# Constant products on TensorE in three gaps between the output projection and the experts

## The chip, the cores and the metric

The kernel runs on one core of a Trainium2 chip. The metric is the device time of one execution, in microseconds (us). An engine's names below are PE (TensorE), DVE (VectorE), ACT (ScalarE), POOL (GpSimd) and SP (SyncE, which only issues DMAs here).

## The reference

One inference step of a one-layer streaming encoder, in f32, over 528 prompt rows (16 meta tokens and 512 frames) and 128 sample rows (8 streams of 16). Cut to what matters:

```python
def layer_tail(x, yc, ya, gc, ga, w_branch, w_out, ln1_g, ln1_b, w_group, b_group, w_router, b_router, w_gate_up, w_down, ln2_g, ln2_b):
    merged = jax.nn.sigmoid(gc) * (yc @ w_branch[0]) + jax.nn.sigmoid(ga) * (ya @ w_branch[1])
    h = layer_norm(ALPHA * x + merged @ w_out, ln1_g, ln1_b)
    Bn, L, D = h.shape
    f = hier_moe(h.reshape(Bn * L, D), w_group, b_group, w_router, b_router, w_gate_up, w_down).reshape(Bn, L, D)
    return layer_norm(ALPHA * h + f, ln2_g, ln2_b)

def hier_moe(x, w_group, b_group, w_router, b_router, w_gate_up, w_down):
    p_group = jax.nn.softmax((x @ w_group + b_group).astype(jnp.float32), axis=-1)
    p_g, g_idx = lax.top_k(p_group, 1)
    ...
    top_vals, top_idx = lax.top_k(jnp.take_along_axis(logits_e, in_group, axis=1), TOP_K_INNER)
    ...
    out, _ = lax.scan(expert_step, jnp.zeros_like(x), (w_gate_up, w_down, gates.T.astype(x.dtype)))
    return out
```

Ahead of `layer_tail` stand a projection of 8 x 1024 columns, a short convolution and a differential attention. Each token is routed to one group of 4 and to two of its 8 experts; there are 32 experts with 1024 x 512 and 256 x 1024 weights.

## The kernel before

The kernel is four blocks that follow each other, and each block ends in a barrier of all engines: `project_and_attend` (projection, attention and the two branch products, to about 778 us), `route` (to about 891 us), `run_experts` (to about 1227 us) and `combine`. Within a block every engine has a program of its own, in the order in which it is written, and the engines meet through semaphores.

`route` works on 640 tokens in `TB` = 5 tiles of 128. On PE, tile by tile, `out_rows` multiplies with `w_out`, `turn_h` transposes the normalised rows and `router` multiplies them with the router's 36 columns (L1071). Behind the last `router` stand two steps. The first waits for `both_ready`, DVE's 0/1 table of the experts chosen, and counts the choices per expert (L1087, L1088). From the counts DVE works out a slot for each choice, and, for each of ten groups of 128 choices, the two factors `place` and `of_block` (half of the latter on POOL); the second step on PE (L1095) multiplies these ten pairs into the table of tokens by block, and `table_done` lets DVE turn it into `choice` and `token`. With that DVE's part of the block ends.

`run_experts` goes through 32 blocks of up to 128 rows. For each, POOL gathers rows of h by `token` (L1382), PE transposes them (L1416), multiplies (`gate_up` L1426 to L1428, `down` L1447 to L1449), and POOL scatters the result. No semaphore tells POOL that `token` is written: it relies on the barrier between the blocks. The weights come through two buffers; SP issues the next load when DVE has split the one before (L1367). ACT and DVE split each weight into a high and a low part, so that a product becomes three.

PE's arrival at the barrier is a drain behind its last instruction of the block that adds to the barrier's gather semaphore; POOL waits until all four others have added, and then releases them.

Of the kernel before, what the change touches and what calls it, by code (L numbers as in the profile page):

```python
# [32 lines left out]
P = 128  # L33
# [29 lines left out]
C_ID, C_SPREAD, C_MASK, C_UPPER = 0, 128, 384, 640  # L63
# [27 lines left out]
def wait(eng, sem, value):  # L91

    if not isinstance(value, int) or value > 0:
        eng.wait_ge(sem, value)
# [848 lines left out]
def route(nc, d, keep):  # L943

    with ExitStack() as ctx:
# [3 lines left out]
        m_hi, m_lo, const, h = keep["x_hi"], keep["x_lo"], keep["const"], keep["h"]  # L949
        weights, eid = keep["weights"], keep["eid"]  # L950
        ident = const[:, C_ID:C_ID + P]
# [33 lines left out]
        bank = [[pb(f"rbank{a}{b}") for b in range(2)] for a in range(2)]  # L985
# [56 lines left out]
        @block.tensor  # L1042
        def _(pe):
            def out_rows(b):

                wait(pe, taken, b - 1)
                for k in range(KT):
                    pe.wait_ge(split_lo, k + 1)
                    rows = slice(P * b, P * (b + 1))
                    for strip in range(2):  # L1050
                        out, cols = bank[b % 2][strip][:], slice(512 * strip, 512 * (strip + 1))
                        pe.matmul(out, m_hi[:, k, rows], w_hi[:, k, cols], start=(k == 0), stop=False)
                        pe.matmul(out, m_hi[:, k, rows], w_lo[:, k, cols], start=False, stop=False)
                        last = pe.matmul(out, m_lo[:, k, rows], w_hi[:, k, cols], start=False, stop=(k == KT - 1))  # L1054
                last.then_inc(out_done, 1)

            def turn_h(b):
                pe.wait_ge(h_ready, b + 1)

                wait(pe, h_taken, 2 * b)  # L1060
                for k in range(KT):
                    last = pe.transpose(bank_h[k // 4][:, P * (k % 4):P * (k % 4 + 1)], h[:, b, P * k:P * (k + 1)], ident)
                    if k % 4 == 3:
                        last.then_inc(h_turned, 1)

            def router(b):
                pe.wait_ge(h_taken, 2 * b + 2)
                if b == 0:
                    pe.wait_ge(small_in, SMALL)
                for k in range(KT):  # L1070
                    last = pe.matmul(tile_logits(b, 1)[:, 0, 0:36], hT[:, k, :], w_router[:, k, :], start=(k == 0), stop=(k == KT - 1))  # L1071
                last.then_inc(logits_done, 1)

            for b in range(TB):
                out_rows(b)
                if b > 1:
                    router(b - 2)
                if b > 0:
                    turn_h(b - 1)
            router(TB - 2)  # L1080
            turn_h(TB - 1)
            router(TB - 1)

            pe.wait_ge(both_ready, 2)
            pe.wait_ge(consts_done, 1)
            flat = both[:].rearrange("p b e -> p (b e)")
            pe.matmul(bank_c[:, 0:EXPERTS * TB], const[:, C_UPPER:C_UPPER + P], flat, start=True, stop=True)  # L1087
            last = pe.matmul(bank_c[:, 256:256 + EXPERTS * TB], ones[:], flat, start=True, stop=True)  # L1088
            last.then_inc(counted, 1)

            for c in range(2 * TB):
                pe.wait_ge(placed, c + 1)
                if c % 2 == 0:
                    pe.wait_ge(blocks_placed, c // 2 + 1)
                last = pe.matmul(bank_h[0][:, 0:BLOCKS], place[:, c, :], of_block[:, c, :], start=(c == 0), stop=(c == 2 * TB - 1))  # L1095
            last.then_inc(table_done, 1)

        @block.scalar
        def _(act):
            for k in range(KT):  # L1100
                act.wait_ge(w_loaded[k], 16)
                act.copy(w_hi[:, k], w_raw[k]).then_inc(split_hi, 1)
            act.wait_ge(consts_done, 1)
            for b in range(TB):
                center(act, pre[:, b % 2, :], pre[:, b % 2, :], mv, scratch, eps, b + 1, (var_ready, root_done))
                for half in range(2):
                    act.wait_ge(h_turned, 2 * b + half + 1)

                    wait(act, logits_done, b)
                    act.copy(hT[:, 4 * half:4 * half + 4, :], bank_h[half][:].rearrange("p (k c) -> p k c", k=4)).then_inc(h_taken, 1)  # L1110

            up_raw, down_raw, (up_hi, _), (down_hi, _) = keep["up_raw"][0], keep["down_raw"][0], keep["up_parts"], keep["down_parts"]
            act.wait_ge(out_done, TB)
            act.wait_ge(keep["up_in"][0], 16)
            for x in range(4):
                act.copy(up_hi[:, 2 * x:2 * x + 2, :], up_raw[:, 2 * x:2 * x + 2, :]).then_inc(keep["up_hi_done"], 1)
            act.wait_ge(keep["down_in"][0], 16)
            for x in range(2):
                act.copy(down_hi[:, 0, x, :], down_raw[:, x, :]).then_inc(keep["down_hi_done"], 1)
            act.wait_ge(shifted_ready, 2)  # L1120
            act.activation(expd[:], shifted[:], ACT.Exp).then_inc(exp_ready, 1)
# [546 lines left out]
def program(nc, d):  # L1668
    with ExitStack() as ctx:
# [22 lines left out]
        with nc.sbuf_tensor("first_up", [P, KT, 512], F32) as up, nc.sbuf_tensor("first_down", [P, 2, D], F32) as down, \  # L1692
                nc.sbuf_tensor("w_hi_space", [P, KT * D], F32R) as w_hi, nc.sbuf_tensor("w_lo_space", [P, KT * D], F32R) as w_lo:

            keep["up_raw"] = [up, x_place("second_up", [P, KT, 512], F32, 0)]
            keep["down_raw"] = [down, x_place("second_down", [P, 2, D], F32, KT * 512)]
            keep["rows"] = x_place("rows", [P, 2, D], F32, KT * 512 + 2 * D)
            keep["y_rows"] = x_place("y_rows", [P, 2, D], F32, KT * 512 + 4 * D)

            keep["w_hi_space"], keep["w_lo_space"] = w_hi, w_lo  # L1700
            keep["up_parts"] = [t[:, 0:KT * 512].rearrange("p (k n) -> p k n", n=512) for t in (w_hi, w_lo)]
            keep["down_parts"] = [t[:, KT * 512:KT * D].rearrange("p (a n) -> p a n", n=D).rearrange("p (b a) n -> p b a n", b=2) for t in (w_hi, w_lo)]
            route(nc, d, keep)
            run_experts(nc, d, keep)
# [25 lines left out]
```

## Time and profile before

| | |
|---|---|
| median of three runs | 1269.34 us (1265.46 to 1271.0) |
| the profiled execution's own time | 1266.94 us |
| its span | 1265.1 us |
| PE busy | 1156.5 us, 91% of the span |
| DVE busy | 734.0 us, 58% |
| ACT busy | 604.1 us, 48% |
| POOL busy | 101.9 us, 8% |
| mean granted clock of PE | 0.961 of 2.4 GHz |

The span runs from the first to the last instruction that the profile holds; the device time has a little around it (1266.94 against 1265.1). A share of busy time is a mean over the four blocks. PE is busy nearly throughout, apart from the stretch around 860 to 895 us, in which the change lies, and one around 1216 to 1227 us. The granted clock is given as a share of 2.4 GHz: 1.00 is 2.4 GHz, 0.50 is 1.2 GHz. A plain f32 product stands in the trace as two records of a weight load and two of a multiply, so eight router products are "x16".

### The profile page before, as it was taken

The numbers are of one execution on the slowest core, as the hardware profiler recorded it, in microseconds if no ns is written. First come the engines' busy times: TensorE is split into PE (matmuls) and PEld (weight loads), VectorE is DVE, ScalarE is ACT, GpSimd is POOL, SyncE is SP. The second block draws the span as 40 slices with busy tenths as digits, with TensorE's granted clock in tenths as the row PEclk, the third lists the DMA queues.
The fourth block names the chain that finished last, engine by engine and source line by source line (L and its number), as shares of the span: only waits on it lengthen the run. The fifth ranks groups of instructions, "written<-read, shape, count | busy, mean of one in ns | idle before, by whom it ended". The sixth has DMA issues, their size and how long they took to land. (4 is left out here: it accounts for less than half of the span.)

```text
span 1265.1 us, 20156 instructions
## 1 busy us (share of the span) xinstructions
PE 1156.5 (91%) x7032; PEld 1010.4 (80%) x7032; DVE 734.0 (58%) x1276; ACT 604.1 (48%) x1006; POOL 101.9 (8%) x96
## 2 busy tenths in 40 slices
PE   5999999999999999999989998992699999999955
PEld 5999989899898998989878897872588787777732
DVE  3325265352643526345365555548699999999926
ACT  3233344433344243443466433212488888888812
POOL 2000000000000000000000000004222111211102
PEclk8999999999999999999989998995799999999978
DMA  6532425233152432515322244515399999999724
GB/s 173 153 94 72 132 60 158 71 101 107 54 160 69 125 93 60 158 56 150 98 57 82 82 135 171 191 78 210 122 365 352 338 353 350 373 356 361 273 73 187
DMA packets 194987, 210.37 MB, mean 166 GB/s; under 512 B 14323, under 2 KB 141811, under 8 KB 194949
## 3 DMA queue, kind: packets, MB, share of 16 engines
q1 hardware_dynamic: 171680, 188.07, 45.5%
q0 software_dynamic: 9664, 11.11, 2.6%
q10 hardware_dynamic: 13604, 10.69, 2.6%
q8 instruction: 22, 0.36, 0.1%
q14 instruction: 17, 0.13, 0.0%
HBM read 200.19 MB, written 32.71 MB: 184 GB/s over the span
## 5 line engine op out<-in xcount | busy, mean ns | idle before, releaser
L317 PE MATMUL bank_u<-x_hi,w_hi 128*128 128x320 f32 (+1 forms) x1024 | 323.8, 316 | 0.4 <-ACT hist_T L523 0.4
L318 PE MATMUL bank_u<-x_lo,w_hi 128*128 128x320 f32 (+1 forms) x1024 | 319.3, 312 | 0.0
L319 PE MATMUL bank_u<-x_hi,w_lo 128*128 128x320 f32 (+1 forms) x1024 | 318.7, 311 | 0.0
L317 PEld LDWEIGHTS bank_u<-x_hi,w_hi 128*128 128x128 f32 x1024 | 193.3, 189 | 8.6 <-issue 6.5
L319 PEld LDWEIGHTS bank_u<-x_hi,w_lo 128*128 128x128 f32 x1024 | 193.3, 189 | 0.0
L318 PEld LDWEIGHTS bank_u<-x_lo,w_hi 128*128 128x128 f32 x1024 | 193.2, 189 | 0.0
L708 DVE TENSOR_TENSOR w_lo<-w_raw,w_hi 128x1024 fp32r<-128x1024 f32 x80 | 97.8, 1222 | 156.2 <-ACT w_hi L512 155.6
L1426 PE MATMUL bank_g<-w_hi_space,xT_hi 128*128 128x512 f32 x256 | 103.0, 402 | 0.0
L1428 PE MATMUL bank_g<-w_hi_space,xT_lo 128*128 128x512 f32 x256 | 100.2, 391 | 0.0
L512 ACT CAST w_hi<-w_raw 128x1024 fp32r<-128x1024 f32 x80 | 83.5, 1043 | 34.7 <-issue 14.4
L1427 PE MATMUL bank_g<-w_lo_space,xT_hi 128*128 128x512 f32 x256 | 100.0, 391 | 0.0
L576 ACT ACTIVATE prob<-bank_s,neg_max 128x512 f32<-128x512 f32 (+4 forms) x80 | 45.7, 571 | 89.3 <-DVE neg_max L776 89.1
L1527 DVE TENSOR_TENSOR w_lo_space<-second_up,w_hi_space 128x1024 fp32r<-128x1024 f32 x64 | 75.5, 1219 | 5.6 <-ACT w_hi_space L1474 5.2
L1527 DVE TENSOR_TENSOR w_lo_space<-first_up,w_hi_space 128x1024 fp32r<-128x1024 f32 x60 | 70.6, 1219 | 2.3 <-ACT w_hi_space L1474 2.3
L1127 POOL MEMSET rows<- 128x2048 f32 x1 | 1.8, 1805 | 835.6 <-PE rbank L1054 835.6
L1474 ACT CAST w_hi_space<-second_up 128x1024 fp32r<-128x1024 f32 x64 | 64.4, 1059 | 7.2 <-DMA second_up<-in_w_gate_up 3.9
L1474 ACT CAST w_hi_space<-first_up 128x1024 fp32r<-128x1024 f32 x60 | 59.9, 1050 | 4.1 <-DMA first_up<-in_w_gate_up 4.0
L1428 PEld LDWEIGHTS bank_g<-w_hi_space,xT_lo 128*128 128x128 f32 x256 | 48.2, 188 | 10.5
L1426 PEld LDWEIGHTS bank_g<-w_hi_space,xT_hi 128*128 128x128 f32 x256 | 48.4, 189 | 9.2
L1427 PEld LDWEIGHTS bank_g<-w_lo_space,xT_hi 128*128 128x128 f32 x256 | 48.4, 189 | 9.2
L1388 POOL DMA_INDIRECT y_choice<-y_rows,choice x32 | 32.5, 1015 | 238.9 <-ACT y_rows L1492 184.2
L1447 PE MATMUL bank_d<-w_hi_space,aT_hi 128*128 128x512 f32 x128 | 49.9, 390 | 1.6 <-DVE aT_lo L1551 1.6
(319 smaller groups left out, 2179.5 us busy)
## 6 DMA issues: line engine op xcount, KB each, us to landing
w_raw<-in_w_in SPq DMA_DIRECT2D x64, 512.0 KB, 4.0
first_up<-in_w_gate_up SPq DMA_DIRECT2D x16, 2048.0 KB, 12.3
second_up<-in_w_gate_up SPq DMA_DIRECT2D x16, 2048.0 KB, 12.0
first_down<-in_w_down SPq DMA_DIRECT2D x16, 1024.0 KB, 10.7
second_down<-in_w_down SPq DMA_DIRECT2D x16, 1024.0 KB, 10.8
k_cache<-in_cache_k SPq DMA_DIRECT2D x16, 512.0 KB
v_cache<-in_cache_v SPq DMA_DIRECT2D x16, 512.0 KB
w_raw<-in_w_branch SPq DMA_DIRECT2D x16, 512.0 KB, 4.3
```

Of the source, the lines that this page charges most:

```text
L317: pe.matmul(out, w_hi[:, u % 2, k, :], x_hi[:, k, cols], start=(k == 0), stop=False)
L318: pe.matmul(out, w_hi[:, u % 2, k, :], x_lo[:, k, cols], start=False, stop=False)
L319: last = pe.matmul(out, w_lo[:, u % 2, k, :], x_hi[:, k, cols], start=False, stop=(k == KT - 1))
L512: act.copy(w_hi[:, u % 2], w_raw[:, u % 2]).then_inc(s["split_hi"], 1)
L576: act.activation(prob[:, m, 0:w], bank_s[m][:, 0:w], ACT.Exp, bias=neg_max[:, m:m + 1], scale=SCALE, accum_out=row_sum[:, m:m + 1]).then_i ...
L708: v.tensor_tensor(w_lo[:, u % 2], w_raw[:, u % 2], w_hi[:, u % 2].bitcast(F32), ALU.subtract).then_inc(s["split_lo"], 1)
L1426: pe.matmul(bank_g[par][:], xT_hi[:, par, k, :], up_hi[:, k, :], start=(k == 0), stop=False)
L1427: pe.matmul(bank_g[par][:], xT_hi[:, par, k, :], up_lo[:, k, :], start=False, stop=False)
L1428: last = pe.matmul(bank_g[par][:], xT_lo[:, par, k, :], up_hi[:, k, :], start=False, stop=(k == KT - 1))
L1447: pe.matmul(bank_d[:, cols], aT_hi[:, k, :], down_hi[:, par, k, cols], start=(k == 0), stop=False)
L1474: act.copy(up_hi[:, 2 * x:2 * x + 2, :], up_raw[par][:, 2 * x:2 * x + 2, :]).then_inc(up_hi_done, 1)
L1527: v.tensor_tensor(up_lo[:, s, :], up_raw[par][:, s, :], up_hi[:, s, :].bitcast(F32), ALU.subtract).then_inc(up_lo_done, 1)
```

## The change

PE gets 60 products of two constant matrices (the upper triangle and the identity, 128 x 128 each, plain f32) behind the last `router`, 50 behind the counts, and 60 behind the table. They write the same 128 columns of a PSUM bank (`rbank11`) that is not read any more. None of them waits for anything.

```diff
             router(TB - 2)
             turn_h(TB - 1)
             router(TB - 1)
 
+            def keep_warm(n):
+
+                for _ in range(n):
+                    pe.matmul(bank[1][1][:, 0:P], const[:, C_UPPER:C_UPPER + P], ident, start=True, stop=True)
+
+            keep_warm(60)
             pe.wait_ge(both_ready, 2)
             pe.wait_ge(consts_done, 1)
             flat = both[:].rearrange("p b e -> p (b e)")
...
             last.then_inc(counted, 1)
 
+            keep_warm(50)
             for c in range(2 * TB):
                 pe.wait_ge(placed, c + 1)
...
             last.then_inc(table_done, 1)
+            keep_warm(60)
```

How PE's instructions stand at the end of `route`, before (-) and after (+); the line numbers behind the change are 6 to 8 higher, `bank_c` takes the counts and `bank_h` the table:

```order
 L1062 MATMUL bank_h<-const_sb,yc 128x128 x8
 L1071 MATMUL bank_c<-w_router_sb,ya 128x36 x8
-L1087 MATMUL bank_c<-both,const_sb 128x160
-L1088 MATMUL bank_c<-both,ones 128x160
-L1095 MATMUL bank_h<-of_block,place 128x41 x10
+L1087 MATMUL rbank<-const_sb 128x128 x60
+L1093 MATMUL bank_c<-both,const_sb 128x160
+L1094 MATMUL bank_c<-both,ones 128x160
+L1087 MATMUL rbank<-const_sb 128x128 x50
+L1102 MATMUL bank_h<-of_block,place 128x41 x10
+L1087 MATMUL rbank<-const_sb 128x128 x60
 L945 UNCONDITIONAL_BRANCH
```

The last 60 stand ahead of L945, the end of the block on PE. On POOL, whose rows are the same before and after but for the line numbers, the block's end and the first gathers stand so (after):

```order
L1149 TENSOR_SCALAR of_block<-column,block_f,choice_id 128x41 x4
L1144 TENSOR_TENSOR w_lo_space<-first_down,w_hi_space 128x1024 [waits down_hi_done]
L945 UNCONDITIONAL_BRANCH
L1385 UNCONDITIONAL_BRANCH [waits barrier_Pool_Activation_PE_DVE_SP_gather]
L1390 DMA rows<-h_rows,token 128x1024 x2
```

The first two gathers (L1390, L1382 before) wait for the barrier's gather side and for nothing else. Nothing moved on POOL; what is new is what PE has to end before it adds to that semaphore.

## Rows read from the trace of the kernel before

**Rows 1.** The page's first line.

```profile
span 1265.1 us, 20156 instructions
```

**Rows 2.** Stretches: time, busy by engine, granted clock, DMA share, GB/s.

```profile
776.00:781.00 5.00, 0.00 (x0) 0.00 (x0) 3.13 (x10) 2.72 (x3) 0.00 (x0) 0.72 0.22 66
...
860.00:872.00 12.00, 0.00 (x0) 0.00 (x0) 10.75 (x28) 1.80 (x2) 7.49 (x4) 0.50 0.99 373
...
900.00:901.00 1.00, 1.00 (x3) 0.73 (x3) 0.84 (x2) 0.56 (x1) 0.29 (x1) 0.50 0.38 111
901.00:902.00 1.00, 1.00 (x6) 0.80 (x5) 0.28 (x1) 0.00 (x0) 0.70 (x1) 0.95 0.21 82
```

**Rows 3.** PE's timeline: start, us, instruction, [idle before it <- what ended it].

```profile
845.09 1.87 PE L1071 MATMUL bank_l<-w_router_sb,ya 128*128 128x36 f32 x16
846.79 1.07 PE L1062 MATMUL bank_h<-const_sb,yc 128*128 128x128 f32 x8
...
852.75 1.48 PE L1062 MATMUL bank_h<-const_sb,yc 128*128 128x128 f32 x8 [2.19 <-DVE yc L940]
854.90 3.62 PE L1071 MATMUL bank_c<-w_router_sb,ya 128*128 128x36 f32 x16 [0.68 <-ACT ya L1110]
872.87 0.90 PE L1087 MATMUL bank_c<-both,const_sb 128*128 128x160 f32 x2 [14.35 <-DVE both L1209]
873.56 0.74 PE L1088 MATMUL bank_c<-both,ones 128*128 128x160 f32 x2
882.19 4.46 PE L1095 MATMUL bank_h<-of_block,place 128*128 128x41 f32 x20 [7.88 <-DVE of_block L1264]
895.39 1.97 PE L1416 MATMUL bank_x<-const_sb,rows 128*128 128x128 f32 x8 [8.74 <-DMA rows<-h_rows,token]
898.00 1.94 PE L1416 MATMUL bank_x<-const_sb,rows 128*128 128x128 f32 x8 [0.64 <-DVE xT_lo L1533]
899.59 0.78 PE L1426 MATMUL bank_g<-w_hi_space,xT_hi 128*128 128x512 f32 x1
...
901.01 0.44 PE L1426 MATMUL bank_g<-w_hi_space,xT_hi 128*128 128x512 f32 x1
```

**Rows 4.** DVE's timeline from the choice of experts to the token table.

```profile
872.62 0.19 DVE L1209 TENSOR_TENSOR both<-first,second 128x32 f32<-128x32 f32 x1
...
874.38 0.09 DVE L1219 MEMSET ahead<- 128x32 f32 x1 [1.50 <-PE bank_c L1088]
...
884.29 0.29 DVE L1264 TENSOR_SCALAR of_block<-column,block_f,choice_id 128x41 f32<-128x41 f32 x1
...
888.81 0.18 DVE L1289 TENSOR_SCALAR above<-bank_h 128x41 f32<-128x41 f32 x1
...
889.97 0.18 DVE L1299 CAST token<-choice_f 128x41 uint32<-128x41 f32 x1
```

**Rows 5.** POOL's timeline, the first gather.

```profile
891.22 1.15 POOL L1382 DMA_INDIRECT rows<-h_rows,token  x1 [4.25 <-POOLq L945]
```

**Rows 6.** Waits of SP from 850 to 1230 us: total, times, longest.

```profile
SPq L1367 <- DVE w_lo_space L1527: 140.8, 29, 19.1
```

**Rows 7.** PE's timeline at three earlier places.

```profile
190.67 0.49 PE L400 MATMUL bank_o<-v_cache,probT 128*128 128x128 f32 x2
190.99 0.39 PE L401 MATMUL bank_o<-v_rows,probT 128*128 128x128 f32 x2
...
227.36 2.42 PE L434 MATMUL bank_o<-w_out_raw,v_rows 128*128 128x512 f32 x8
229.62 0.60 PE L444 MATMUL bank_t<-const_sb,kT 128*128 128x128 f32 x4
...
781.21 0.80 PE L1052 MATMUL rbank<-w_hi_space,x_hi 128*128 128x512 f32 x1 [5.69 <-DVE w_lo_space L1155]
...
785.14 0.39 PE L1052 MATMUL rbank<-w_hi_space,x_hi 128*128 128x512 f32 x1
```

**Rows 8.** Timeline behind the barrier that opens the route block, ACT.

```profile
778.85 1.99 ACT L1102 CAST w_hi_space<-w_out_raw 128x1024 fp32r<-128x1024 f32 x2 [1.13 <-PEq L107]
```

## Prediction

> **What bounds the kernel now.** I read the page first: one core, a span of 1265.1 us, TensorE (PE) busy for most of it [rows 1]. Then the table of stretches [rows 2]: from 860 to 872 us PE stands still at a granted clock of 0.50 (1.2 GHz), and it is still at 0.50 over 900 to 901, when the first expert's products already run; it is back at 1.00 (2.4 GHz) from about 901.1 (0.95 over 901 to 902). Then PE's timeline [rows 3], which gives the three gaps into which the change writes:
>
> - gap 1: from the last router product to L1087 at 872.87, 14.35 us idle, ended by VectorE's (DVE's) `both`;
> - gap 2: from L1088 to L1095 at 882.19, 7.88 us idle, ended by DVE's `of_block`;
> - gap 3: from the last L1095 record, about 886.65 (882.19 + 4.46), to the first expert's transposes at 895.39, 8.74 us idle, ended by the gathered `rows`.
>
> In all this time DVE is the path. Its timeline [rows 4] goes from `both` (872.62) over the wait for the counts (874.38, 1.50 idle) and the tables (884.29 is the last `of_block`) to `token`, which ends at 890.15 (889.97 + 0.18). GpSimd (POOL) had no work of its own left, but its first gather starts at 891.22, 1.07 us after DVE's end [rows 5]; the order listing shows why: the route block ends in a barrier of all engines, and POOL's gather stands behind its gather side. So the thing to ask of any work added to PE is when PE reaches that barrier. Today it is there at 886.65, 3.5 us before DVE.
>
> After it, the expert phase passes a late start on in full. SyncE (SP) spends 140.8 us in waits for a weight buffer to come free [rows 6], so the loads are issued by the consumers' progress, at most two experts ahead, and those two are loaded in either version.
>
> **What a product costs.** An added product is a plain f32 one, 128 rows by 128 columns, which the trace records as two load-and-multiply pairs. No row shows a chain of them, so I bound it.
> - Low end: the router products (36 columns, same weight load) at clock 1.00: 16 records from 845.09 to the next group at 846.79 [rows 3], 0.106 us each, so 0.213 us a product. At 0.50 the same product takes 3.62 us for 16 records, of which the last lasts 0.41: 0.214 a record, 0.43 a product. Both are the price of the load alone; the multiply of 128 columns can't be cheaper.
> - Nearest by multiply: L434, eight records of 320 columns on average, from 227.36 to 229.62 [rows 7]: 0.2825 us each, and 128/320 of that is 0.113, so 0.226 a product.
> - High end: L400 and L401 are the very shape, one product each, and start 0.32 apart (190.67, 190.99) [rows 7]; but they stand among products of another weight width.
>
> I take 0.225 us at the high clock, and 0.43 at the low one.
>
> A rule of the Trainium skill speaks for the high end. "TensorE: Matmul & The Clock Gate", section "Back-to-back issue gap", gives about 81 ns for each load-and-multiply pair of 128 columns in a stream (bf16), and "FP8 and Floating Point Precision", "TensorE Precision Notes", says that true FP32 takes four passes; four times 81 ns would be an estimate of 0.324 a product. By that the sum would be that of the second rival below instead of mine.
>
> **When the clock rises.** PE works without a break from 854.90 (router, 3.62 us) into the new products. Rows show how long after such a start the clock came back: at 781.21 PE starts cold and at 785.14 its products are at 0.39 us [rows 7], 3.9 us later; at 895.39 it starts and the short spacing begins at about 901.1, 5.7 us later with a 0.64 us pause in it [rows 3]. So here it rises between 858.6 and 860.6; I take 860.0, 1.7 us after the new products begin (858.3: the router group ends at 858.52, less the 0.41 of its last record, plus 0.21). Those 1.7 us run at half speed and cost 0.85.
>
> **Gap 1, 60 products.** 858.3 + 60 x 0.225 + 0.85 = 872.65. The cover is the 14.35 us wait for `both`, ready at 872.8: nothing is late. It is nearly used up; each 0.01 us on a product puts 0.6 us on the path from here on.
> L1087 and L1088 (160 columns) now run at the high clock. Today they take 1.43 us from 872.87 to the end of the last record [rows 3]; I take 0.8, so `counted` comes 0.6 earlier and DVE's chain ends at 889.5 instead of 890.15. That is the only gain before the barrier.
>
> **Gap 2, 50 products.** They start at 873.4 and end at 873.4 + 11.25 = 884.65. The cover ends at 881.6 (882.19 less 0.6), so the table products (L1095) start 3 us late. But they no longer run at 0.21 us a record (4.46 us in all): 20 records x 0.107 = 2.15, end 886.8, 887.0 with the last one's latency. DVE reads the table at 888.2 (888.81 less 0.6) [rows 4]: hidden, by 1.2 us.
>
> **Gap 3, 60 products.** 886.8 + 60 x 0.225 = 900.3, and about 0.15 until the last has ended: 900.45. Here the cover is only the rest of DVE's chain, to 889.5. The barrier needs PE, and PE signals it with a drain behind its last product, so POOL's gather starts at 900.45 + 1.07 = 901.5 instead of 891.22: **+10.3 us**. Queued behind it are all gathers, hence the first transposes, and with them ACT, DVE and SP. That PE's block end holds the others back is shown by the block before: ACT's and DVE's first work in the route block is put down to PE's sequencer at the barrier ([rows 8] has ACT's).
>
> **The warm start after it.** Rows land 4.17 us after the gather starts (891.22 to 895.39), so PE idles from 900.45 to about 905.7, 5.2 us. The block before shows what that does: PE was idle 5.69 us before 781.21, the clock fell within the stretch (0.72 over 776 to 781 [rows 2]), and the first products took 0.80 us [rows 7]. So I count nothing for it. If the clock stayed up it would give back: transposes 1.97 and 1.94 instead of 1.07, less the part that waits for DVE, some 1.7, and the first three products 1.42 instead of 0.69 (899.59 to 901.01), 0.7: 2.4 us [rows 3].
>
> **Sum.** +10.3 us, on the profiled execution's own time of 1266.94: 1277.2. That execution lies 2.4 below the median of the runs (1269.34), so I forecast 1269.34 + 10.3 = **1279.6**.
> With 0.213 a product: gap 1 ends before `both`, gap 2 at 884.05, the table at 886.2, gap 3 at 899.0, +0.15: +9.0. With 0.246, about a tenth dearer than I take: gap 1 ends at 873.9 (1.1 late), gap 2 at 886.75, table at 888.9, gap 3 at 903.7: +13.7. That is the likeliest case's own range, 1278.3 to 1283.
>
> **Rivals.**
> - *The clock stays high over the 5.2 us idle.* +10.3 - 2.4 = +7.9, 1277.2. For it: 5.2 is less than the 5.69 that did let it fall. Against: before 852.75 PE was idle only 2.19 us, and the router products at 854.90 already run at the low clock [rows 3]. Chance 0.06.
> - *A product costs 0.32 us,* the L400 spacing. Gap 1 ends at 858.3 + 19.2 + 0.85 = 878.35, gap 2 at 878.9 + 16 = 894.9, table at 897.05, gap 3 at 916.25, 916.4 with the end: +26.3, 1295.6. Against: L434 and the router are as plain f32 and much denser; the wide spacing comes where the weight width changes. Chance 0.10.
> - *The change doesn't do what it says: the clock stays at 0.50.* At 0.43 a product gap 1 ends at 884.1, gap 2 at 906.7, the table at 911, gap 3 at 936.9: +46.8, 1316. Against: it rose during transposes and f32 work elsewhere. Chance 0.04.
> - *Not slower: PE's share of the barrier doesn't wait for its products to end.* The gather then starts at 890.6 and rows are there at 894.8, but PE itself gets to the transposes only when its own queue is through, at 900.3 instead of 895.39, now warm (-2.4): +2.6, 1271.9, within the noise. It decides if PE's signal goes out before 889.5, when 48 of the 60 products are still to run. The same skill page ("Architectural detail") gives TensorE a queue of 64; as each product is four instructions, at most 16 of them, 3.6 us by my price, could be queued behind a signal sent early, an estimate that would leave +6.7, 1276, and not this rival's full price. Chance 0.06.
>
> The likeliest case holds the other 0.74. Faster by over 0.5% (6.3 us, about what a measurement of this kernel can tell from no change) would need a gain that no row offers: all the time spent at the low clock on the path is worth 0.6 + 2.4 us. I leave 0.02 for it. Same: 0.06 from the last rival and 0.03 from the first one and the spread of the runs (1265.46 to 1271.0), 0.09. Slower: 0.89. The range leaves out the 0.32 us product, the low clock and the last rival: from 1275 (9.0, less 3 for the spread) to 1288 (13.7, plus 5 for the spread and for products a little dearer than 0.246).
>
> **What the profile after would show.** Right: the granted clock 1.00 from about 860 to 900; L1088's end and DVE's chain 0.6 us earlier; three groups of new products, 0.225 us each, the third ending near 900.4; POOL's first gather 1 us after that and not after `token`; the clock at 0.50 again at the first transposes; the expert phase as long as before. Wrong: new products 0.3 us apart; a gather that starts while PE still multiplies; transposes of 1.07 us at the first expert; or an expert phase that takes up part of the delay, which I exclude because its loads are issued by its consumers.

## The result and the profile after

The changed kernel takes 1282.02 us (median of four runs, 1281.04 to 1284.82), against 1269.8 for the kernel before (1265.46 to 1271.0) on the same chip. The ratio is 1.0103, 95% interval 1.0076 to 1.0129: 13.1 us slower (9.6 to 16.4). The profiled execution took 1281.04 us and its span is 1279.2, 14.1 longer than before.

PE's timeline over the three gaps, where [rows 3] showed it before. Each new product is two records, so x120 is 60 products.

```profile
855.47 3.63 PE L1071 MATMUL bank_c<-w_router_sb,ya 128*128 128x36 f32 x16 [0.67 <-ACT ya L1118]
858.90 16.11 PE L1087 MATMUL rbank<-const_sb 128*128 128x128 f32 x120
874.85 0.44 PE L1093 MATMUL bank_c<-both,const_sb 128*128 128x160 f32 x2
875.13 0.43 PE L1094 MATMUL bank_c<-both,ones 128*128 128x160 f32 x2
875.40 11.33 PE L1087 MATMUL rbank<-const_sb 128*128 128x128 f32 x100
886.56 2.32 PE L1102 MATMUL bank_h<-of_block,place 128*128 128x41 f32 x20
888.72 13.64 PE L1087 MATMUL rbank<-const_sb 128*128 128x128 f32 x120
907.14 1.97 PE L1424 MATMUL bank_x<-const_sb,rows 128*128 128x128 f32 x8 [4.78 <-DMA rows<-h_rows,token]
909.74 1.94 PE L1424 MATMUL bank_x<-const_sb,rows 128*128 128x128 f32 x8 [0.64 <-DMA rows<-h_rows,token]
```

The gaps of 14.35 and 7.88 us are full. The third group ends at 888.72 + 13.64 = 902.36, and the first transposes start at 907.14 instead of 895.39, as slow as before (1.97 us instead of a warm 1.07). From 875.40 to 886.56 are 50 products: 0.223 us each.

DVE's timeline at the points of [rows 4], and POOL's first gather, in [rows 5] before:

```profile
873.06 0.19 DVE L1217 TENSOR_TENSOR both<-first,second 128x32 f32<-128x32 f32 x1
...
875.64 0.09 DVE L1227 MEMSET ahead<- 128x32 f32 x1 [2.32 <-PE bank_c L1094]
...
885.55 0.29 DVE L1272 TENSOR_SCALAR of_block<-column,block_f,choice_id 128x41 f32<-128x41 f32 x1
...
890.08 0.18 DVE L1297 TENSOR_SCALAR above<-bank_h 128x41 f32<-128x41 f32 x1
...
891.24 0.18 DVE L1307 CAST token<-choice_f 128x41 uint32<-128x41 f32 x1
```

```profile
903.41 1.15 POOL L1390 DMA_INDIRECT rows<-h_rows,token  x1 [15.17 <-POOLq L945]
```

`token` is written at 891.42, but the gather starts at 903.41, 1.05 us behind PE's last constant product. POOL sat 15.17 us at the end of its block, 4.25 before. The gather is 12.2 us later than before.

The stretches (time; busy PE, PEld, DVE, ACT, POOL; granted clock; DMA share; GB/s), as in [rows 2]:

```profile
863.00:864.00 1.00, 1.00 (x7) 1.00 (x7) 1.00 (x2) 0.00 (x0) 1.00 (x2) 0.50 1.02 418
864.00:865.00 1.00, 1.00 (x10) 1.00 (x10) 1.00 (x1) 0.00 (x0) 1.00 (x1) 0.96 1.03 418
865.00:902.00 37.00, 37.00 (x333) 37.00 (x332) 20.49 (x83) 0.24 (x1) 8.61 (x8) 1.00 0.30 106
...
905.00:906.00 1.00, 0.00 (x0) 0.00 (x0) 0.00 (x0) 0.00 (x0) 0.87 (x1) 0.52 0.40 99
906.00:907.00 1.00, 0.00 (x0) 0.00 (x0) 0.00 (x0) 0.00 (x0) 0.00 (x0) 0.50 0.33 78
...
922.00:925.00 3.00, 3.00 (x10) 2.32 (x9) 3.00 (x5) 2.97 (x5) 0.99 (x1) 0.52 0.28 78
```

The clock came back at about 864.1, stayed at 2.4 GHz through 902, and fell at about 905 while PE waited for the rows. So the products did what their name says for as long as they ran, and nothing of it reached the experts. There is a second fall, over 922 to 925, inside the second expert, which the kernel before does not have.

### The profile page after: what moved, and what is told of

Same layout as the page of the kernel before. It is cut to its first block and busy times, and to the rows that moved or that the text cites. A ratio compares the mean times of both kernels' runs of the same rounds, so it can differ in the third digit from the quotient of the medians.

```text
span 1279.2 us, 20836 instructions
## 1 busy us (share of the span) xinstructions
PE 1199.2 (94%) x7372; PEld 1052.5 (82%) x7372; DVE 735.2 (57%) x1276; ACT 604.7 (47%) x1006; POOL 102.1 (8%) x96
## 5 line engine op out<-in xcount | busy, mean ns | idle before, releaser
L512 ACT CAST w_hi<-w_raw 128x1024 fp32r<-128x1024 f32 x80 | 83.5, 1043 | 34.9 <-PE bank_u L319 14.5
L1541 DVE TENSOR_TENSOR xT_lo<-bank_x,xT_hi 128x512 fp32r<-128x512 f32 x64 | 41.4, 686 | 24.3 <-ACT xT_hi L1494 23.1
L1494 ACT CAST xT_hi<-bank_x 128x512 fp32r<-128x512 f32 x64 | 34.9, 600 | 38.9 <-PE bank_x L1424 38.4
## 6 DMA issues: line engine op xcount, KB each, us to landing
second_down<-in_w_down SPq DMA_DIRECT2D x16, 1024.0 KB, 10.8
```

The source lines that it names most:

```text
L512: act.copy(w_hi[:, u % 2], w_raw[:, u % 2]).then_inc(s["split_hi"], 1)
L1541: v.tensor_tensor(xT_lo[:, par, s, :], bank_x[half][:].rearrange("p (k c) -> p k c", k=4), xT_hi[:, par, s, :].bitcast(F32), ALU.subtract) ...
```

## Experiments

Each is compared with the kernel before, run on the same chip between its own runs: 14 to 23 runs of before, and 4 to 12 of each. A time difference is the ratio's distance from 1, times 1270. The traces are of one execution each, and PE's last router group starts anywhere from 853.57 to 856.95 in them (854.90 before), so where two traces are compared below, the distance from that start is given.

**The last 60 left out.**

```diff
             last.then_inc(table_done, 1)
-            keep_warm(60)
```

> 60 and 50 products as in the change, none in gap 3. Theory (the barrier waits for the last 60): PE is through with its part before VectorE writes the token table, so the first gather starts 1.1 us after token again, 2.3 us or less behind the kernel before (1.3 of it because the clock rose late in gap 1); total -1 to +2 us against before. Rival (each added product costs wherever it stands, by contention or because the code behind it is moved): 110 of the 170 products are still there, so 8 to 9 of the 13 us stay.

1270.99 us; ratio 1.0004 (0.9989 to 1.0019), +0.5 us (-1.4 to +2.4). Its PE and its POOL:

```profile
888.26 2.33 PE L1102 MATMUL bank_h<-of_block,place 128*128 128x41 f32 x20
897.93 1.97 PE L1423 MATMUL bank_x<-const_sb,rows 128*128 128x128 f32 x8 [7.34 <-DMA rows<-h_rows,token]
```

```profile
894.20 1.15 POOL L1389 DMA_INDIRECT rows<-h_rows,token  x1 [4.24 <-POOLq L945]
```

POOL's wait is 4.24 us again, 4.25 before. With 110 of 170 products still there, all the measurable loss is gone. The rival of a cost per product, by contention or by moved code, falls.

**Only the last 60.**

```diff
-            keep_warm(60)
             pe.wait_ge(both_ready, 2)
...
-            keep_warm(50)
```

> Only the 60 products in gap 3. Theory: they start near 886.5, at the low clock until it rises (2 to 4 us later), and end at about 901.5 to 903; the gather follows 1.1 us later, so +11 to +13 us, nearly all that the change costs, though 110 products are gone. Rival (cost per product): +4 to +5 us.

1281.98 us; 1.0085 (1.0065 to 1.0105), +10.8 us (8.3 to 13.3). PE's and POOL's timelines:

```profile
880.69 4.46 PE L1100 MATMUL bank_h<-of_block,place 128*128 128x41 f32 x20 [7.89 <-DVE of_block L1270]
884.95 16.03 PE L1087 MATMUL rbank<-const_sb 128*128 128x128 f32 x120
```

```profile
902.03 1.15 POOL L1388 DMA_INDIRECT rows<-h_rows,token  x1 [16.55 <-POOLq L945]
```

Sixty products cost what the whole change costs, within the intervals. Their last one ends at 900.98 and the gather follows 1.05 us later. Here they start at the low clock, so they take 16.03 us instead of 13.64.

**Twice as many at the end.**

```diff
-            keep_warm(60)
+            keep_warm(120)
```

> 120 products in gap 3 instead of 60. Theory (nothing else bounds the barrier than PE's last product): 60 more at 0.223 us, 13.4 us more than the change, so +25.5 to +26.5 us against before, first gather 13.4 us later. Rival (part of the delay comes from elsewhere, or the later start is partly made up in the expert phase): clearly less than +25.

1293.48 us; 1.0191 (1.0171 to 1.0211), +24.3 us (21.7 to 26.8). In its timeline, DVE and POOL:

```profile
889.50 0.19 DVE L1307 CAST token<-choice_f 128x41 uint32<-128x41 f32 x1
```

```profile
915.07 1.15 POOL L1390 DMA_INDIRECT rows<-h_rows,token  x1 [28.57 <-POOLq L945]
```

POOL waits 28.57 us, 13.4 more than the 15.17 of the change: exactly 60 products at 0.223. The total of +24.3 lies under the 25.5 to 26.5 that I expected, but its interval holds them, so by the times a small part made up later isn't excluded. The trace has none made up: from the router group to the second expert's transposes of `act_rows` (the step behind its `gate_up`) are 90.16 us, 27.7 more than the 62.42 before.

**The change once more,** for a second trace of the same kernel.

> The change itself once more, for a second trace. Theory: 0.223 us a product, the clock back at 1.00 about 5 us after the first of them, the first gather 12 us later than before, total +12 to +13 us. What is open is the 3.4 us at the low clock at 922 us, behind the first expert, which the first trace of it shows and the kernel before does not: if it belongs to the late start it is here again, if it is chance it is gone and the span is 1.7 us shorter.

1285.35 us; 1.0112 (1.0096 to 1.0129), +14.2 us (12.2 to 16.4). POOL waits 15.17 us again. The second fall of the clock is there again, as its stretches show:

```profile
924.00:927.00 3.00, 3.00 (x9) 2.32 (x8) 3.00 (x6) 3.00 (x4) 0.99 (x1) 0.50 0.46 126
928.00:930.00 2.00, 2.00 (x11) 1.65 (x10) 1.83 (x2) 1.57 (x2) 0.00 (x0) 1.00 0.97 334
```

**The last 60 moved behind the barrier,** to the start of PE's program in the expert block.

```diff
             last.then_inc(table_done, 1)
-            keep_warm(60)
...
         @block.tensor
         def _(pe):
+            for _ in range(60):
+                pe.matmul(bank_a[:, 0:P], const[:, C_UPPER:C_UPPER + P], ident, start=True, stop=True)
+
             def turn_rows(j, n, par):
```

> 60 and 50 products as in the change, and the last 60 moved from the end of the route block to the start of PE's program in the expert block, so the barrier does not wait for them. Theory: the first gather starts at 1.1 us after token (about 892.5), its rows lie ready by 897, and PE reaches its first transposes at about 905.5 with the clock still high: 10 us later than before instead of 11.75, first transposes 1.05 us instead of 1.97, total +7 to +9 us. Rival (it matters only that PE has 60 products to run, the barrier adds nothing): +12 to +13 us, as the change.

1277.93 us; 1.0056 (1.0035 to 1.0077), +7.1 us (4.4 to 9.8). PE and POOL:

```profile
892.20 16.54 PE L1417 MATMUL bank_a<-const_sb 128*128 128x128 f32 x120 [2.85 <-PEq L945]
908.58 1.04 PE L1426 MATMUL bank_x<-const_sb,rows 128*128 128x128 f32 x8
```

```profile
892.95 1.15 POOL L1389 DMA_INDIRECT rows<-h_rows,token  x1 [4.25 <-POOLq L945]
```

The gather is no longer held (4.25), and the rows lie ready long before PE is through. The same 60 products then cost what PE itself is late, less the warm start (1.04 instead of 1.97). They took 16.54 us, since the clock fell in the 2.85 us that PE waited at the barrier, so PE was about 3 us later than I expected. The interval just touches that of the first measurement of the change (from 1.0076) and lies below that of the second, on another chip (from 1.0096). In the traces, from the router group to the second expert's transposes of `act_rows` are 72.33 us, against 76.33 in the change and 62.42 before.

**Counts that fit the gaps.**

```diff
-            keep_warm(60)
+            keep_warm(54)
             pe.wait_ge(both_ready, 2)
...
-            keep_warm(50)
+            keep_warm(36)
...
-            keep_warm(60)
+            keep_warm(18)
...
         @block.tensor
         def _(pe):
+            for _ in range(20):
+                pe.matmul(bank_a[:, 0:P], const[:, C_UPPER:C_UPPER + P], ident, start=True, stop=True)
+
             def turn_rows(j, n, par):
```

> 54 products in gap 1, 36 in gap 2, 18 in gap 3 and 20 at the start of PE's program in the expert block, behind the barrier, each count made to end before what ends the gap. Theory: nothing is late, the counts come 0.6 us earlier, and the clock is still high at the first transposes (1.07 instead of 1.97 us) and the first products: -3 us, -1 if the clock rises as late in gap 1 as it did in the changed kernel. Rival (the chip lets the clock fall all the same between the parts, or the added products cost by themselves): +0 to +8 us, first transposes 1.9 us.

1266.88 us; 0.9969 (0.9957 to 0.9982): 3.9 us faster than the kernel before (2.3 to 5.5). PE's timeline:

```profile
886.63 4.26 PE L1087 MATMUL rbank<-const_sb 128*128 128x128 f32 x36
891.84 4.70 PE L1418 MATMUL bank_a<-const_sb 128*128 128x128 f32 x40 [0.95 <-PEq L945]
896.70 1.09 PE L1427 MATMUL bank_x<-const_sb,rows 128*128 128x128 f32 x8 [0.16 <-DMA rows<-h_rows,token]
898.86 1.16 PE L1427 MATMUL bank_x<-const_sb,rows 128*128 128x128 f32 x8 [1.06 <-DVE xT_lo L1544]
```

PE waits 0.95 us at the barrier and 0.16 us for the rows, and the first transposes take 1.09 and 1.16 us. This is the warm start that the change did not get. From the router group to the first gather the trace has 35.65 us, 0.7 less than before (36.32), and from there to the second expert's transposes of `act_rows` 24.20, 1.9 less than before (26.10).

**The fitted counts in the first two gaps alone.**

```diff
-            keep_warm(18)
...
-            for _ in range(20):
-                pe.matmul(bank_a[:, 0:P], const[:, C_UPPER:C_UPPER + P], ident, start=True, stop=True)
```

> 54 and 36 products in gaps 1 and 2 and none behind the table. Theory: the counts come up to 0.6 us earlier and that is all, since the clock has fallen again by the first transposes (1.97 us): -0.6 to +0.5 us. Rival (a high clock in the first two gaps is what the fitted version gains by): -2 to -3 us as that one.

1270.26 us; 0.9999 (0.9986 to 1.0013), -0.1 us (-1.8 to +1.7). PE idles 9.78 us before the first transposes, and they take 1.97 us:

```profile
896.38 1.97 PE L1423 MATMUL bank_x<-const_sb,rows 128*128 128x128 f32 x8 [9.78 <-DMA rows<-h_rows,token]
...
909.60 1.74 PE L1423 MATMUL bank_x<-const_sb,rows 128*128 128x128 f32 x8
```

So by the times the gain of the fitted version comes with the 38 products around the barrier, though the two were measured on different chips. What the first two gaps give by themselves is too little for the times: the trace has 35.73 us from the router group to the first gather, 0.6 less than before, but also the second fall of the clock (the 1.74 us at 909.60), which costs more than that.

**The fitted version without gap 1.**

```diff
-            keep_warm(54)
...
-            keep_warm(36)
+            keep_warm(28)
...
-            keep_warm(18)
+            keep_warm(16)
```

> The fitted version without the 54 products in gap 1, and with 28 in gap 2, 16 in gap 3 and 20 behind the barrier. Theory: the clock comes back about 5 us after the first of the 28, in time for the table products; nothing is late by more than 0.5 us at the barrier and the first transposes run at the high clock, so -1.5 to -2.5 us, as the fitted version but for the 0.6 us of earlier counts. Rival (the clock must have been high from gap 1 on for the warm start): the first transposes take 1.9 us, -0.5 to +1 us.

1266.97 us; 0.9977 (0.9962 to 0.9993): 2.9 us faster (0.9 to 4.8). First transposes, from PE's timeline:

```profile
895.39 1.09 PE L1426 MATMUL bank_x<-const_sb,rows 128*128 128x128 f32 x8
```

64 products from gap 2 on are enough for the warm start. Whether gap 1 adds its 0.6 us can't be told from two intervals that overlap. The traces have 36.17 us from the router group to the first gather here, 35.65 with gap 1 filled.

**Transposes instead of products,** two for one.

```diff
-                for _ in range(n):
-                    pe.matmul(bank[1][1][:, 0:P], const[:, C_UPPER:C_UPPER + P], ident, start=True, stop=True)
+                for _ in range(2 * n):
+                    pe.transpose(bank[1][1][:, 0:P], const[:, C_UPPER:C_UPPER + P], ident)
```

The loop behind the barrier is changed in the same way (40 transposes).

> The fitted version with two transposes in place of each product (0.107 us each at the high clock, so the same time). If transposes raise and hold the clock as products do, it is as the fitted version, -2 to -3.5 us. If they do not, 108 of them take 23 us from 860 on, the counts come 9 us late, the 36 + 40 behind them take 8 us each, and the total is +18 to +24 us with the granted clock at 0.50 throughout.

1266.18 us; 0.9966 (0.9956 to 0.9976): 4.3 us faster (3.0 to 5.6), as the fitted version. Its stretches, and PE's timeline at the first expert:

```profile
859.00:863.00 4.00, 4.00 (x21) 4.00 (x21) 4.00 (x2) 3.34 (x4) 4.00 (x2) 0.50 1.01 367
863.00:864.00 1.00, 1.00 (x8) 1.00 (x7) 1.00 (x2) 0.00 (x0) 1.00 (x2) 0.69 1.07 438
864.00:882.00 18.00, 17.84 (x161) 17.37 (x159) 14.26 (x56) 0.24 (x1) 4.80 (x4) 1.00 0.49 185
...
908.00:911.00 3.00, 3.00 (x13) 2.81 (x13) 2.54 (x4) 2.10 (x5) 0.18 (x1) 0.50 0.05 16
```

```profile
895.19 1.09 PE L1427 MATMUL bank_x<-const_sb,rows 128*128 128x128 f32 x8 [0.31 <-DMA rows<-h_rows,token]
897.67 1.92 PE L1427 MATMUL bank_x<-const_sb,rows 128*128 128x128 f32 x8 [1.38 <-DMA rows<-h_rows,token]
```

The clock rose while PE ran nothing but these transposes, 4.8 us after the first of them (the router's products stood directly ahead), and stayed up through the gaps and the first transposes of rows (1.09 us). In this execution it did not last: PE then waited 1.38 us for rows, the clock went down at about 897.8, just as the second transposes began (they took 1.92 us), and it was down once more over 908 to 911. The profiled execution took 1270.13 us, the slowest of the nine (median 1266.18), so it does not stand for the others.

## Why the prediction was right, and where its sizes were off

**The step that carries the result held.** I wrote that PE "signals it with a drain behind its last product, so POOL's gather starts at 900.45 + 1.07". It started 1.05 and 1.06 us behind PE's last product in the two traces of the change. Taking the last group away, leaving it alone, doubling it and moving it behind the barrier each moved POOL's wait as that step says: 4.24, 16.55, 28.57 and 4.25 us against 15.17.

**The price of a product:** 0.225 forecast, 0.223 measured. The L434 scaling (0.226) was the right row, and the L400 spacing the wrong one. So the second rival falls, and with it the estimate of 0.324, four times the pair figure of the Trainium skill ("TensorE: Matmul & The Clock Gate", "Back-to-back issue gap"): this trace has 0.223.

**When the clock rises: this term was mis-sized.** I let it rise 1.7 us after the new products began, by counting from the router's products. It rose 5.2 us after (864.1 against 858.90), 8.6 us after the router's start at 855.47, where my two rows had 3.9 and 5.7. At half speed the 3.5 us more cost 1.75. In all kernels with fillers in gap 1 it was 4.4 to 5.7 us from the first of them, and 7.9 to 9.1 from the router's start. What failed is that I took two rows for the range. The first expert's transposes and products, the same instructions each time, started at the low clock in seven traces, and the clock came back 5.6 to 8.4 us after their start. Whether the router's products ahead of the new ones counted for anything stays open, as no run leaves them out. (The lower end of my 858.6 to 860.6 was also added up wrong: 854.90 + 3.9 is 858.8. I used 860.0.) Together with a start 0.6 us later in this execution (858.90 against 858.3), it makes gap 1 end at 874.85 instead of 872.65, 1.6 us behind `both` (873.25), where I had 0.2 us in hand. From there on, until the last product, everything on PE was as forecast: 0.71 us for the counts against 0.8, then 11.16 against 11.25, 2.16 against 2.15, and 13.64 against 13.65 with the end.

**Hidden things stayed hidden.** The table was ready at 888.88 and DVE read it at 890.08. Here my "1.2 us" of slack was 1.2.

**The gain of earlier counts was lost.** I gave DVE's chain 0.6 us. The counts were 0.72 faster but 1.6 later, so the chain ended 1.3 us later than before (891.42 against 890.15); 0.4 of that is that `both` itself was later. It cost nothing, because the barrier waited for PE anyway.

**The sum.** I forecast 1279.6 and a range of 1275 to 1288, and the measured time is 1282.02. In the profiled executions the gather is 12.2 us later instead of 10.3; the late rise of the clock, 1.75, is most of the difference of 1.9. The rows landed in 3.7 us instead of 4.2, so the first transposes are 11.75 later. The clock then came back 8.1 us after their start, 5.7 before, and fell once more over 922 to 925, which cost the next expert 1.6 us. PE's transposes of `act_rows`, behind an expert's `gate_up`, are 12.9 us later than before for the first expert, and 14.5 for the second. PE's timeline before:

```profile
907.97 0.44 PE L1436 MATMUL bank_a<-const_sb,act_rows 128*128 128x128 f32 x2 [1.94 <-DVE act_rows L1547]
...
917.32 0.38 PE L1436 MATMUL bank_a<-const_sb,act_rows 128*128 128x128 f32 x2
```

And after:

```profile
920.86 0.44 PE L1444 MATMUL bank_a<-const_sb,act_rows 128*128 128x128 f32 x2 [1.94 <-DVE act_rows L1555]
...
931.80 0.38 PE L1444 MATMUL bank_a<-const_sb,act_rows 128*128 128x128 f32 x2
```

At the end of the span it is 14.1, so the expert phase gave back 0.4 us at most, as its loads by their consumers let me expect. My sum had nothing for the clock's later return in the experts (12.9 less 11.75, 1.1 us) nor for the second fall (1.6). The upper part of my range stood there for dearer products, and what went into it was the clock, so that the range held is in part luck.

The fall lies behind the 1.94 us pause at 920.86, which every version has. Five of the seven profiles that start the experts at the low clock show it (the change twice, only the last 60, 120 at the end, the first two gaps alone), and two do not (the kernel before, the last 60 left out). In the five the clock had come back 6.6 to 8.4 us after the first transposes, in the two 5.7 and 5.6. A sixth with it is the version with transposes, in which the clock had gone down ahead of the second transposes. The three whose first expert runs at the high clock do not show it. So it goes with a first expert at the low clock, but not each time; what decides it stays open.

**The rival of a clock that stays high** over the idle before the rows fell: PE idled 4.78 us and the clock went down 2.7 us after its last product. **The rival on the other side** fell too. It priced PE's own queue at 2.6 us; with the last 60 behind the barrier, where POOL does not wait for them, they cost 7.1. There they started 2.85 us late and ran 3 us longer because the clock had fallen.

**The price of a warm start,** 2.4 us, left out the second fall. In the traces the fitted version gains 1.9 us behind the gather against the kernel before, whose trace has no second fall, and 3.7 (24.20 against 27.94 from the gather to the second expert's `act_rows`) against the first two gaps alone, whose trace has it. By the times the one gains 3.9 us and the other 0.1, on different chips. How often the kernel before has the second fall in its other executions isn't shown, so how much of the 3.9 comes from avoiding it is open.

## What to carry to other kernels

Filler on an engine is free only up to the next point where others wait for that engine, and a block's end is such a point even when no semaphore names it. So look up what ends each gap: fillers must end before it, and those meant to bridge a barrier must be split, some ahead of it (as many as the slowest engine leaves room for) and the rest behind it. Here 60 products in one piece ahead of the barrier cost 11 us, and 38 split around it, with the earlier gaps filled, gained about 4. The margin can be thin: in one trace with fillers split in this way, the clock went down behind a pause of 1.38 us between two groups of transposes.

Keeping the clock up is worth the work that runs slow on the critical path and no more: a few transposes and products here, which is 0.3% of the kernel.

## What the runs showed of the hardware that I had not expected

- The same instructions, started at 1.2 GHz, got 2.4 GHz after very different times: the first expert's transposes and products after 5.6 to 8.4 us in seven traces. With fillers in gap 1 PE was busy for 7.9 to 9.1 us from the router's start before the clock rose, and in the version from gap 2 on 3.8 us from the counts (2.6 from the first filler).
- The clock rose from 0.50 to 1.00 while PE ran nothing but transposes of a constant matrix, 4.8 us after the first of them, and stayed up over them as it did over products.
- Where PE stood still long enough, the clock fell 2.1 to 3.1 us after its last instruction (2.7 in the change, 902.4 to about 905; 2.1 in the wait at the barrier with the last 60 behind it). It stayed up through a pause of 1.94 us in the three versions whose first expert ran at the high clock, and went down at the end of one of 1.38 us in the version with transposes.
- Two products of the same shape start 0.32 us apart among products of another weight width, and 0.223 in a stream of their own.
